# Loading the delta scan's level masks and the first two heads' start states during the input projection

### What is the reference?

```python
def token_mixers(h, P, l, latent):
    q_a, k_a, v_a, qkv_b, z_b, b_b, a_b, gt_a, gt_b = jnp.split(h @ P['w_in'][l], offsets, axis=-1)
    ...
    q_b, k_b, v_b, g_b, beta_b = delta_inputs(qkv_b, b_b, a_b, P['conv_w'][l], P['dn_a_log'][l], P['dn_dt_bias'][l])
    if latent is None:
        s0 = jnp.zeros((B, 2, DN_HEADS, DN_DK, DN_DV), F32)
    else:
        rope, ctx_k, ctx_v, ctx_s = latent
        s0 = ctx_s.astype(F32)
    o_b, s_fin = bidir_delta(q_b, k_b, v_b, g_b, beta_b, s0)
    ...

def gated_delta_chunked(q, k, v, g, beta, s0):
    ...
    t_inv = lax.linalg.triangular_solve(a_mat, jnp.broadcast_to(eye, a_mat.shape),
                                        left_side=True, lower=True, unit_diagonal=True)
    u = jnp.einsum('nbhij,nbhjv->nbhiv', t_inv, vc * bc[..., None])
    w = jnp.einsum('nbhij,nbhjk->nbhik', t_inv, kb * jnp.exp(gc)[..., None])
    ...
    def step(S, xs):
        v_new = u_c - jnp.einsum('bhck,bhkv->bhcv', w_c, S)
        o_c = jnp.einsum('bhck,bhkv->bhcv', qd_c, S) + jnp.einsum('bhij,bhjv->bhiv', qk_c, v_new)
        S = S * jnp.exp(gl_c)[..., None, None] + jnp.einsum('bhck,bhcv->bhkv', kd_c, v_new)
        return S, o_c
```

### What was edited?

`dnx` grows by 128 columns, and a new tile `s00` of 512 columns behind `lev` holds the states of heads 0 and 1 for both directions. The masks and `s00` are loaded once in each layer at the start of the projection, behind GpSimd's clearing of the convolution's pads; `s0` then loads heads 2 to 7 alone, where it was loaded before. `state` reads `s00` in the first pair and waits for a semaphore of its own; in the other pairs it reads `s0`.

```diff
--- before.py
+++ after.py
@@ -169,7 +169,7 @@
         hT = turn_.enter_context(nc.sbuf_tensor("hT", [P, 2, KC, G * P], F32R))
         fT = turn_.enter_context(nc.sbuf_tensor("fT", [P, 2, 2, 4, P], F32R))
         turn_.close()
-        dnx = sb("dnx", [P, WRING * 2 * UNIT + 2 * 2048 + 2048])
+        dnx = sb("dnx", [P, WRING * 2 * UNIT + 2 * 2048 + 2048 + P])
 
         def cut(t, at, shape):
             n = 1
@@ -226,7 +226,8 @@
         junk = slot((G, P))
         s0 = cut(dnx, at[0], (DH, 2, P))
         lev = cut(dnx, at[0] + 2048, (LEV_W,))
-        assert at[0] + 2048 + LEV_W <= dnx.shape[1]
+        s00 = cut(dnx, at[0] + 2048 + LEV_W, (2, 2, P))
+        assert at[0] + 2048 + LEV_W + 4 * P <= dnx.shape[1]
 
         acc = [cut(hreg, 256 * s, (G, P)) for s in range(2)]
         l2s = [cut(hreg, 512 + 512 * s, (2, G, P)) for s in range(2)]
@@ -307,6 +308,7 @@
         s_gain = sem("gains_in")
         s_lev = sem("levels_in")
         s_st = sem("states_in")
+        s_st0 = sem("first_states_in")
         init_a = steps("init_act", 1, ["cond", "sel", "id"])
         init_p = steps("init_pe", 1, ["condT"])
         clr_v = steps("mod_cleared", 1, ["mod", "next"])
@@ -684,6 +686,9 @@
                 pool.wait_ge(nrm_p.sem, nrm_p.at("bc1", l, 0))
                 lg.inc(pool.memset(qkv[:, :, :, 0:PAD], 0.0), "pads")
                 lg.inc(pool.memset(qkv[:, :, :, PAD + P:TP], 0.0), "pads")
+                pool.dma_start(lev, A["levels"]).then_inc(s_lev, 16)
+                for d in range(2):
+                    pool.dma_start(s00[:, :, d, :], A["state%d" % l][0, d, 0:2].rearrange("h k v -> k h v")).then_inc(s_st0, 16)
                 if l == 0:
                     pool.wait_ge(clr_v.sem, clr_v.at("next"))
                     first_biases(1)
@@ -722,9 +727,8 @@
                 pool.wait_ge(l2_v.sem, l2_v.at("nm1", l, 3))
                 wait_used(pool, u_proj[l] + U_PROJ - 1)
 
-                pool.dma_start(lev, A["levels"]).then_inc(s_lev, 16)
                 for d in range(2):
-                    pool.dma_start(s0[:, :, d, :], A["state%d" % l][0, d].rearrange("h k v -> k h v")).then_inc(s_st, 16)
+                    pool.dma_start(s0[:, 2:DH, d, :], A["state%d" % l][0, d, 2:DH].rearrange("h k v -> k h v")).then_inc(s_st, 16)
 
                 pool.wait_ge(cnv_a.sem, cnv_a.at("s1", l, QKV_CH // 2 - 1))
                 for m in (2, 4, 5):
@@ -1307,10 +1311,11 @@
 
                 def state(i, s):
                     h = 2 * i + s
-                    pe.wait_ge(s_st, 32 * (l + 1))
+                    src = s0 if i else s00
+                    pe.wait_ge(s_st if i else s_st0, 32 * (l + 1))
                     pe.wait_ge(dh_a.sem, dh_a.at("tok%d" % s, l, i))
                     for x in range(2):
-                        ins = mm(ps[:, 6, 256 * x:256 * x + 256], ch(1 - x, h, 1), s0[:, h].rearrange("p d v -> p (d v)"),
+                        ins = mm(ps[:, 6, 256 * x:256 * x + 256], ch(1 - x, h, 1), src[:, h].rearrange("p d v -> p (d v)"),
                                  start=True, stop=True)
                     ohd.inc(ins, "kS%d" % s)
```

### What did one profiled run look like?

The page is one execution under the profiler, slowest core; times in us unless marked ns, Lnnn a source line. Parts: engine busy times, 40 slices in busy tenths (PEclk is TensorE's granted clock), DMA queues, the critical chain, the costliest instruction groups (busy, mean ns, idle before and its releaser), DMA issues.

```text
span 2207.5 us, 30213 instructions
## 1 busy us (share of the span) xinstructions
PE 2079.7 (94%) x11648; PEld 1753.5 (79%) x11648; DVE 1573.0 (71%) x1581; ACT 1202.8 (54%) x1299; POOL 173.3 (8%) x207
## 2 busy tenths in 40 slices
PE   5999899989997999899996999999999999999996
PEld 2988677768996998687775888888888888888884
DVE  3778355755444777455746888898898888898885
ACT  2544333634334544333634777777777767777773
POOL 2021232000000021223000000000000000000000
PEclk9999999999998999999997999999999999999998
DMA  8645355445553554343352999999999999999993
GB/s 286 195 155 173 130 182 187 154 132 163 186 192 99 158 185 154 126 144 125 126 190 85 378 346 372 354 363 352 352 364 348 357 356 365 351 362 357 360 361 122
DMA packets 254537, 537.79 MB, mean 244 GB/s; under 512 B 9540, under 2 KB 56708, under 8 KB 252356
## 3 DMA queue, kind: packets, MB, share of 16 engines
q1 hardware_dynamic: 250884, 527.16, 68.0%
q0 software_dynamic: 3520, 8.75, 1.2%
HBM read 532.21 MB, written 3.67 MB: 243 GB/s over the span
## 4 chain that ended last, share of the span: by engine, by line
issue 51%; PE 1%; DVE 0%; ACT 0%; POOL 0%; DVEq 0%; POOLq 0%; ACTq 0%
PE ps L1335 0%; PE ps L1343 0%; PE ps L1345 0%; PE ps L1143 0%; ACT dnx L901 0%; POOL small L650 0%; PE ps L1362 0%; ACT dnx L890 0%; DVE xt L1716 0%; DVEq L132 0%; PE ps L1354 0%; DVE dnx L1920 0%; PE ps L1366 0%; PE ps L1391 0%; DVE dnx L1934 0%
## 5 line engine op out<-in xcount | busy, mean ns | idle before, releaser
L451 DVE TENSOR_TENSOR wsp<-ring,wsp 128x2048 fp32r<-128x2048 f32 x341 | 776.9, 2289 | 138.8 <-ACT wsp L446 137.2
L446 ACT ACTIVATE wsp<-ring 128x2048 fp32r<-128x2048 f32 x341 | 650.6, 1915 | 216.0 <-PE ps L1128 215.4
L1125 PE MATMUL ps<-wsp,hT 128*128 128x512 f32 (+1 forms) x3328 | 740.7, 371 | 11.2 <-DVE hT L1691 4.7
L1125 PEld LDWEIGHTS ps<-wsp,hT 128*128 128x128 f32 x3328 | 576.0, 189 | 116.1 <-issue 6.2
L1128 PE MATMUL ps<-wsp,hT 128*128 128x512 f32 (+1 forms) x1664 | 388.7, 367 | 0.1
L1128 PEld LDWEIGHTS ps<-wsp,hT 128*128 128x128 f32 x1664 | 290.1, 189 | 52.4 <-DVE wsp L451 0.5
L1125 PE MATMUL ps<-wsp,fT 128*128 128x512 f32 x1072 | 265.6, 392 | 2.6 <-ACT wsp L446 2.6
L451 DVE TENSOR_TENSOR wsp<-qreg,wsp 128x2048 fp32r<-128x2048 f32 x112 | 252.1, 2287 | 12.6 <-ACT wsp L446 11.9
L1125 PEld LDWEIGHTS ps<-wsp,fT 128*128 128x128 f32 x1072 | 201.9, 189 | 45.2 <-issue 3.4
L446 ACT ACTIVATE wsp<-qreg 128x2048 fp32r<-128x2048 f32 x112 | 212.8, 1916 | 10.8 <-PE ps L1128 10.8
L1920 DVE TENSOR_TENSOR dnx<-ps,dnx 128x512 f32<-128x512 f32 x96 | 66.2, 690 | 109.6 <-PE ps L1345 109.1
(11 more groups left out here) (281 smaller groups left out, 1907.9 us busy)
## 6 DMA issues: line engine op xcount, KB each, us to landing
ring<-in_w_e_up SPq DMA_DIRECT2D x112, 1024.0 KB, 7.4
qreg<-in_w_e_gate SPq DMA_DIRECT2D x110, 1024.0 KB, 6.8
ring<-in_w_e_down SPq DMA_DIRECT2D x110, 1024.0 KB, 7.1
ring<-in_w_in SPq DMA_DIRECT2D x60, 1024.0 KB, 5.3
ring<-in_w_ada SPq DMA_DIRECT2D x48, 1024.0 KB, 5.3
ring<-in_w_ff_gate SPq DMA_DIRECT2D x11, 1024.0 KB, 5.4
ring<-in_w_ff_up SPq DMA_DIRECT2D x11, 1024.0 KB, 5.4
ring<-in_w_ff_down SPq DMA_DIRECT2D x11, 1024.0 KB, 5.5
```

The costliest lines, as they stand in the source:

```text
L446: act.activation(part(u, 0), unit(u), ACT.Copy).then_inc(unit_hi, 1)
L451: dve.tensor_tensor(part(u, 1), unit(u), part(u, 0).bitcast(F32), ALU.subtract).then_inc(unit_lo, 1)
L1125: mm(o, (hi, lo)[x], part(u, 0)[:, c:c + wide], start=(first and x == 0), stop=False)
```

### How long did it take before?

| | |
|---|---|
| time, median of 3 runs | 2206.95 us (2206.27 to 2210.33) |
| profiled execution: time, span | 2209.33 us, 2207.5 us |
| TensorE, VectorE, ScalarE, GpSimd busy | 94%, 71%, 54%, 8% of the span |
| mean granted TensorE clock | 0.979 of full speed |
| traffic | 537.79 MB, mean 244 GB/s |
| `ring<-in_w_in`, 60 loads of 1024 KB | 5.3 us each from issue to landing |
| `dnx<-in_levels`, 2 loads of 832 KB | 5.6 us |
| `dnx<-in_state`, 4 loads of 512 KB | 6.7 us |

### Did it help?

The kernel needs nearly the same time, 0.35% less.

| | before | after |
|---|---|---|
| time, median | 2208.06 us (2205.26 to 2212.57, 10 runs) | 2201.03 us (2198.12 to 2202.47, 10 runs) |
| ratio | | 0.9965, 95% interval 0.9956 to 0.9974 |
| profiled execution: time, span | 2209.33 us, 2207.5 us | 2199.32 us, 2197.5 us |
| TensorE, VectorE, ScalarE, GpSimd busy | 94%, 71%, 54%, 8% | 95%, 72%, 55%, 8% |
| mean granted TensorE clock | 0.979 | 0.981 |

The changed kernel is faster by 0.35%: the ratio makes 7.7 us of 2208.06 (interval 5.7 to 9.7), the two medians alone differ by 7.0. The new median is 0.5 us above the top of the range, 2200.5; the ratio applied to the earlier median of 2206.95 gives 2199.2 us, inside that range.

What follows compares the result with a forecast made beforehand. The prediction took the kernel there as bound by a wait, then a chain of small TensorE, ScalarE and VectorE steps. Wait 8.4 plus clock 3.0 made 11.4 us off 2206.95: 2195.5 us, range 2192.5 to 2200.5.

Steps and rivals of the forecast that it cites:

- The removed wait: At the first head's state product: start 3.95 us earlier in layer 0, about 4.4 us in layer 1, 8.4 us together.
- a wait that the prediction had weighed: At the scans' start, in the slower case: half the removed wait turns into waits for ScalarE; slower had chance 0.02.
- The clock: Behind the wait: 6.00 us of matmuls at 0.53 shrink to 3.2; half of 2.8 us counted, 1.5 per layer, 3.0 us.
- the step from the scans to the whole time: Whole kernel: the chain behind shifts as a whole, so the full 11.4 us comes off the time.
- The feared contention: At the projection's start: 1,088 KB more per layer compete with w_in units, 10.6 us, giving 2212 us; slower 0.02.
- The masks: At the projection's start: moved with heads 0 and 1 in one sum of 11.4 us, without a term of their own.

### Why was the prediction right in direction and place, and too large in size?

**The main cause.** The kernel is faster because the first head's state product no longer waits for a transfer. Before, it started 8.41 and 8.90 us behind GpSimd's first issue (243.78 - 235.37 and 916.63 - 907.73 us); now 4.61 and 4.63 us, right behind the copied tokens. The two scans became 5.77 and 6.02 us shorter, 11.8 us in all. The states of heads 0 and 1 alone, with the masks left at the projection's end, gave scans as short within 0.2 us (157.13 and 152.72 against 156.97 and 152.68 us), and the kernel's ratio was 0.9958 (0.9945 to 0.9971).

**The removed wait, forecast 8.4 us.** The product's start moved by 3.80 and 4.27 us, 8.1 in all. This term held. The first head's merge came to wait 1.07 us for ScalarE, a wait that the prediction had weighed; the second head's still came 5.73 us earlier, so that wait did not eat into the gain.

**The clock, forecast 3.0 us.** The prediction took half of what matmuls at a granted clock of 0.53 lose. The scans' gain beyond the earlier start is 11.8 - 8.1 = 3.7 us. With the wait left in place and 18 idle-filling matmuls put into it, the product's four matmuls fell from 2.07 to 1.13 us and the scans by 3.9 us beyond what an earlier landing explains. So the clock was worth about 1.9 us a layer, not 1.5. The effect was rightly named, but the half had no row behind it, and that it came so near is partly luck. After the change the clock behind the product stayed at 1.00. The Trainium skill, "TensorE: Matmul & The Clock Gate", section "What's actually happening", says that the engine's clock is gated between two levels by how busy the engine has been of late; the traces agree, with 0.53 behind the idle 4.40 us (1.2 GHz for most of that stretch) and 1.00 (2.4 GHz) when it was filled or gone.

**What failed: the step from the scans to the whole time.** The prediction took its 11.4 us off the whole kernel as if nothing else moved. The scans gave it, 11.8 us; the timed gain is 7.7 us (5.7 to 9.7). The spans of the two traces differ by 10.0 us; the traced execution of the kernel before was 1.3 us above its median, that of the changed kernel 1.7 us below. The rest of the kernel, span minus scans, took 1886.1 and 1884.3 us in two executions of the kernel before, and 1887.8, 1886.1, 1896.0 and 1887.8 us in four executions with the fully shortened scans (the full change, the states alone early, the loads 70 us later, and the narrow product's idle time filled). With the masks alone early, and with the wait kept but filled, it took 1888.9 and 1889.1 us.

Three kinds of pieces are seen in it. One is the narrow product ahead of each projection (32 matmuls with weights of 32 columns): 1.93 us at full clock, 3.1 to 3.6 us when slow, on the path. In layer 0 it was slow in one of the two traces of the unchanged kernel and quick in the other, behind the same 1.41 us of idle. In layer 1 it was quick in both, and slow (3.30 or 3.31 us) in all five traces with shorter scans that did not fill the idle time. But the output stage of layer 1, from the scan's end to GpSimd's next step, was 1.7 us shorter with the shorter scans (92.1 us at a granted clock of 1.00 in the changed kernel, 93.8 us at 0.98 before), which balances it. The second is the stretch from the end of layer 0's scan to the clearing of the pads in layer 1, in which the narrow product of layer 1 lies: 329.6 and 326.5 us in the two executions of the unchanged kernel, 329.4 in the changed one, up to 332.6 in the others. The third is an idle piece in the experts, 5.1 us of it in one execution, which was itself 7.0 us above its kernel's median.

These show that the rest moves by several us, and by 3.1 us in one stretch of the unchanged kernel; they do not show why the median kept back some 4 us. The unchanged kernel timed against itself gave 1.001 (1.000 to 1.002), about 2 us. With the states alone early the timed gain was 6.4 to 12.1 us, and with the idle time filled 6.2 to 12.1: there the 11.6 and 11.7 us of the scans lie inside the interval. So a part of the 4 is within what the timing can't tell. This stays open.

**The feared contention, given little weight.** It was named as the strongest way to a slower time: 1,088 KB a layer that compete with the projection's weight units (w_in), 10.6 us. Layer 0's projection did start 1.85 us later in the changed kernel's trace, and with the masks left behind it did not. But that later start is the narrow product's: with all the early loads moved 70 us away its slow form (3.64 us) was there again, and it was slow (3.30 us) in the unchanged kernel's second trace too. From GpSimd's second load of biases to the projection's end the stretch was 182.08 us before and 182.09 after, so the loads cost nothing that the traces show.

**The masks.** The prediction moved them in one sum with the states. With the masks alone early the scans gained 4.6 and 3.3 us: 832 KB no longer stood ahead of the states in the queue, and a state load of 512 KB landed 5.0 us behind its issue, where it took 6.7; with the states alone early the masks' move was worth nothing.

### What carries over to other kernels?

When the first small step of a stage waits for a transfer that is issued behind a buffer wait, load only the part that this step reads into a place that is free earlier; here 256 KB a layer did what 1,088 KB did. Count the slow matmuls behind a long idle time as a second term beside the wait, and measure it by filling the wait with idle work. And when the expected gain is half a per cent, profile the unchanged kernel twice before a shift of 3 us in another stage is put down to the change. The Trainium skill, "DMA: Bandwidth & Descriptors", section "Rules for kernel authors", advises to issue a transfer early and wait on its semaphore late; the run with the states alone early shows it, with the product 0.14 us behind the tokens.

### What was not expected of the hardware?

The same 32 narrow matmuls, behind the same idle times, took 1.93 us in one execution of the unchanged kernel and 3.30 us in another, with granted clocks of 1.00 and 0.54. Layer 1's, behind the same 1.41 us, took 1.93 us in both executions of the unchanged kernel and 3.30 us in the changed one, so that a stage which the change does not touch took another time. Five matmuls put into those 1.41 us went with 1.93 us in both layers of the one execution traced. In the changed kernel's layer 0 the 32 took 3.64 us, and a window over them reads 1.00. That is no measured clock: this trace has no entry of the clock before 54.4 us, the matmuls ran from 50.41 to 54.05 us, and a stretch without an entry reads 1.00. There the duration alone tells of the slow stretch.
